# Context tokens first: their recurrence moved under the modulation, the latent recurrence under the context tiles' expert gathers

### Which function is being tuned?

```python
def _rglru_mixer(h_ctx, h_lat, w_in, conv_w, conv_b, gate_w, gate_b, lam, w_out, need_ctx):
    def branches(h):
        gate, xr = jnp.split(h @ w_in, 2, axis=-1)
        return jax.nn.gelu(gate, approximate=False), _dwconv_centred(xr, conv_w, conv_b)

    gate_c, x_c = branches(h_ctx)
    gate_l, x_l = branches(h_lat)
    ys_c, ys_l = [], []
    for d in range(2):
        a_c, b_c = _rglru_coeffs(x_c, gate_w[d], gate_b[d], lam[d])
        a_l, b_l = _rglru_coeffs(x_l, gate_w[d], gate_b[d], lam[d])
        ...
        h_c = _linear_scan(a_c, b_c, jnp.zeros_like(b_c[:, 0]))
        h_l = _linear_scan(a_l, b_l, h_c[:, -1])
        ...
    y_l = ((ys_l[0] + ys_l[1]).astype(h_lat.dtype) * gate_l) @ w_out
    y_c = (((ys_c[0] + ys_c[1]).astype(h_ctx.dtype) * gate_c) @ w_out) if need_ctx else None
    return y_c, y_l

def _peer(h, w_q, sub_keys, u_tab, v_tab):
        ...
        u = jnp.take(u_tab, idx, axis=0)
        act = jax.nn.gelu(jnp.einsum('chkd,cd->chk', u, hc).astype(F32), approximate=False)
        w = (g * act).astype(hc.dtype)
        return jnp.einsum('chk,chkd->cd', w, jnp.take(v_tab, idx, axis=0))

def reference(...):
    for i in range(DEPTH):
        sh1, sc1, g1, sh2, sc2, g2 = _modulation(c, mod_w[i], mod_b[i])
        csh1, csc1, cg1, csh2, csc2, cg2 = _modulation(c_ctx, mod_w[i], mod_b[i])
        h_lat = x * (1.0 + sc1) + sh1
        h_ctx = ctx * (1.0 + csc1) + csh1
        ...
        x = _post_norm(x, g1 * y_lat, ln_g[i, 0], ln_b[i, 0])
        f_lat = _peer((x * (1.0 + sc2) + sh2).reshape(-1, d), peer_w_q[i], peer_sub_keys[i], peer_u[i], peer_v[i])
        x = _post_norm(x, g2 * f_lat.reshape(x.shape), ln_g[i, 1], ln_b[i, 1])
        ...
    return x
```

### What does the change do?

`modulation`, `lru_mixer` and layer 0's `post_mixer` are replaced by two stages. `front` loads the modulation weights in 24 pieces of 2 MB; their matmuls write two columns each at output partitions 0, 32, 64 and 96 of one bank. After the first four pieces the context tokens' recurrence begins, one chunk in seven steps, with two more pieces of modulation in each chunk; the context's output projection and norm follow. `peer_context` gathers for the two context tiles and puts one piece of the latent tokens' work after each of the 128 batches on VectorE, ScalarE and TensorE: queries and scores of heads 3 to 7, transposes, the latent recurrence, output projection, norm. Layer 0's `peer` then has four tiles instead of six. The recurrence works in 10 chunks of 128 channels throughout, without the way through DRAM; its gate weights are laid out as up to three 128x128 blocks per chunk (28 in all, for each of 2 directions and 2 gates). No VectorE share of the modulation remains. `layout` arranges the weights on the host to match. The rest of the program is unchanged.

```diff
-def modulation(nc, a, mod, x):
...
+class Recurrence:
...
+    def tensor(self, pe):
...
+        def gates(c, d):
+            if d == 0:
+                pe.wait_ge(self.gate_in[c % W], (c // W + 1) * 16)
+                pe.wait_ge(self.conv_done, min(c + 2, NC))
+            if c or d:
+                pe.wait_ge(self.tanh_done, 2 * c + d)
+            for part, out in ((0, self.pr), (1, self.pi)):
+                for m, other in enumerate(near(c)):
+                    last = nc.tensor.matmul(out, self.gate_w[c % W][:, m, d, part, :], self.xc[other % 4],
+                                            start=m == 0, stop=m == len(near(c)) - 1)
+            last.then_inc(self.gates_ps, 1)
+        for c in range(STEPS):
+            if c < NC:
+                pe.wait_ge(self.x_in[c % W], (c // W + 1) * 16)
+                if c:
+                    pe.wait_ge(self.conv_done, c)
+                project(self.px, self.xw[c % W], range(0, 4))
+            yield
+            if c < NC:
+                project(self.px, self.xw[c % W], range(4, KC)).then_inc(self.x_ps, 1)
+            yield
+            if c >= 2:
+                gates(c - 2, 1)
+            yield
+            if c < NC:
+                pe.wait_ge(self.g_in[c % W], (c // W + 1) * 16)
+                if c:
+                    pe.wait_ge(self.gelu_done, c)
+                project(self.pg, self.gw[c % W], range(0, 3))
+            yield
+            if c < NC:
+                project(self.pg, self.gw[c % W], range(3, 6))
+            yield
+            if c < NC:
+                project(self.pg, self.gw[c % W], range(6, KC)).then_inc(self.g_ps, 1)
+            yield
+            if 1 <= c <= NC:
+                gates(c - 1, 0)
+            yield
+    def scalar(self, act):
+        nc, carry = self.nc, self.carry
+        def decays(c, d):
+            n = 2 * c + d
+            act.wait_ge(self.gates_ps, n + 1)
+            if c:
+                act.wait_ge(self.scan_done, n - 1)
+                if d:
+                    act.wait_ge(self.y_done, c)
...
+            nc.scalar.activation(self.tr[d], self.pr, ACT.Tanh, scale=0.5, bias=bias[:, 0:1])
+            nc.scalar.activation(self.ti[d], self.pi, ACT.Tanh, scale=0.5, bias=bias[:, 1:2]).then_inc(self.tanh_done, 1)
+            act.wait_ge(self.tanh_done, n + 1)
+            once, minus, twice = (carry.decay[:, c, d, j:j + 1] for j in range(3))
+            nc.scalar.activation(self.av[d], self.tr[d], ACT.Exp, scale=once, bias=once)
+            nc.scalar.activation(self.a2[d], self.tr[d], ACT.Exp, scale=twice, bias=twice)
+            nc.scalar.activation(self.tr[d], self.tr[d], ACT.Tanh, scale=minus, bias=minus).then_inc(self.dec_done, 1)
+        def roots(c):
+            for d in range(2):
+                act.wait_ge(self.v_done, 2 * c + d + 1)
+                nc.scalar.activation(self.a2[d], self.a2[d], ACT.Sqrt, scale=0.25).then_inc(self.root_done, 1)
+        def gate(c):
+            act.wait_ge(self.g_ps, c + 1)
+            nc.scalar.activation(self.y[:, c, :], self.pg, ACT.Gelu).then_inc(self.gelu_done, 1)
+        for c in range(STEPS):
+            if c >= 2:
+                decays(c - 2, 0)
+            yield
+            yield
+            yield
+            if c >= 2:
+                decays(c - 2, 1)
+            yield
+            yield
+            if c >= 2:
+                roots(c - 2)
+            yield
+            if c < NC:
+                gate(c)
+            yield
+    def vector(self, dve):
...
+        for c in range(STEPS + 1):
+            if c >= 3:
+                scan(c - 3, 1)
+            yield
+            if c >= 3:
+                finish(c - 3)
+            if c == STEPS:
+                return
+            if c >= 2:
+                driven(c - 2, 0)
+            yield
+            if c < NC:
+                convolve(c, 0)
+            yield
+            if c < NC:
+                convolve(c, 1)
+            yield
+            if c >= 2:
+                driven(c - 2, 1)
+            yield
+            yield
+            if c >= 2:
+                scan(c - 2, 0)
+            yield
...
+def front(nc, a, mod, x, ident, carry):
+    GROUPS, LANES, PAIRS = DEPTH * MOD // (4 * HALF), 4, KC // 2
+    NBUF, WORK = 5, 4096
+    lane = [slice(32 * j, 32 * j + 2) for j in range(LANES)]
+    with Stage(nc, "front") as s:
+        ps = s.ps("ps", [P, 8, HALF])
+        lru = Recurrence(s, nc, a, carry.region, ps, CTX, True, carry, False)
+        silu = s.sb("silu", [P, KC, 2])
+        work = s.sb("work", [P, NBUF * WORK])
+        wbuf = [work[:, u * WORK:(u + 1) * WORK].rearrange("p (j k n) -> p j k n", j=LANES, k=2) for u in range(NBUF)]
...
+                for n in range(4):
+                    load_mod(n)
+                sp.dma_start(x[:, 0:CTX_TILES, :], a["ctx"].rearrange("(t p) d -> p t d", p=P)).then_inc(ctx_in, 16)
+                sp.dma_start(carry.cols[:], a["lru_cols"]).then_inc(cols_in, 16)
+                lru.load_x(sp, 0)
+                lru.load_g(sp, 0)
+                load_mod(4)
+                lru.load_x(sp, 1)
+                lru.load_gate(sp, 0)
+                lru.load_g(sp, 1)
+                for c in range(NC):
+                    load_mod(5 + 2 * c)
+                    load_mod(6 + 2 * c)
+                    if c + 1 < NC:
+                        lru.load_gate(sp, c + 1)
+                    if c + 2 < NC:
+                        lru.load_x(sp, c + 2)
+                        lru.load_g(sp, c + 2)
+                    if c == 5:
+                        sp.dma_start(x[:, CTX_TILES:, :], a["x"].rearrange("(t p) d -> p t d", p=P)).then_inc(x_in, 16)
+                sp.wait_ge(pair_done, GROUPS * PAIRS)
+                sp.dma_start(wo, a["lru_w_out"].rearrange("(k p) n -> p k n", p=P)).then_inc(wo_in, 16)
...
+                sp.wait_ge(x_in, 16)
...
+                def mod_pair(n):
+                    g, p = divmod(n, PAIRS)
+                    if p == 0 and g >= 2:
+                        pe.wait_ge(row_done, (g - 1) * LANES)
+                    pe.wait_ge(w_in[n % NBUF], (n // NBUF + 1) * 16)
+                    for k in range(2):
+                        for j in range(LANES):
+                            last = nc.tensor.matmul(ps[lane[j], 4 + g % 2, :], silu[:, 2 * p + k, :], wbuf[n % NBUF][:, j, k, :],
+                                                    start=p == 0 and k == 0, stop=p == PAIRS - 1 and k == 1)
+                    last.then_inc(pair_done, 1)
+                for n in range(PAIRS):
+                    mod_pair(n)
...
+                pe.wait_ge(hT_done, 2)
+                n = PAIRS
+                for slot, _ in enumerate(lru.tensor(pe)):
+                    if slot % SLOTS == 5 and n < GROUPS * PAIRS:
+                        mod_pair(n)
+                        mod_pair(n + 1)
+                        n += 2
+                pe.wait_ge(wo_in, 16)
+                for t in range(CTX_TILES):
+                    pe.wait_ge(row_done, GROUPS * LANES)
+                    for h in range(2):
+                        for k in range(NC):
+                            if t == 0 and h == 0:
+                                pe.wait_ge(lru.y_done, k + 1)
+                            last = nc.tensor.matmul(out_bank(t)[:, h, :], lru.y[:, k, t * P:(t + 1) * P],
+                                                    wo[:, k, h * HALF:(h + 1) * HALF], start=k == 0, stop=k == NC - 1)
+                    last.then_inc(o_ps, 1)
...
+                for slot, _ in enumerate(lru.vector(dve)):
+                    c = slot // SLOTS
+                    if slot % SLOTS == 0 and c % 2 == 0 and 2 <= c <= 2 * (GROUPS - 1):
+                        add_rows(c // 2)
...
-def lru_mixer(nc, a, mod, projected, mixed, x, ident, wo):
...
+def peer_context(nc, a, mod, h2, h2T, x, ident, carry):
+    T = CTX_TILES
+    LT = TILES - CTX_TILES
+    N = T * PH
+    NJ = TOPK // BATCH
+    EARLY = 3
+    Q_SLOTS, TURN_SLOTS = 2 * (PH - EARLY) + 1, 4
+    SCALED = Q_SLOTS + TURN_SLOTS
+    with Stage(nc, "both") as s:
+        acc = s.ps("acc", [P, 2, 2, HALF])
+        side = s.ps("side", [P, 4, HALF])
+        lru = Recurrence(s, nc, a, carry.region, side, SEQ, False, carry, True)
...
+                def load_wq(h):
+                    if h >= EARLY:
+                        sp.wait_ge(q_ps, h - EARLY + 1)
+                    sp.dma_start(wq[h % 3], a["peer_wq"][0, h]).then_inc(wq_in[h % 3], 16)
...
+                lru.load_gate(sp, 0)
+                sp.wait_ge(q_ps, PH)
+                lru.load_x(sp, 0)
+                lru.load_g(sp, 0)
+                for c in range(1, NC):
+                    lru.load_x(sp, c)
+                    lru.load_g(sp, c)
...
+                    if c >= 2:
+                        lru.load_gate(sp, c - 1)
+                lru.load_gate(sp, NC - 1)
...
+                beside = background()
+                for g in range(N):
+                    u, t, more = g % 2, g // PH, g + 2 < N
```

(157 more changed lines are left out.)

810 lines of the change are left out of this document (526 added, 284 removed).

### What did one profiled run look like?

How to read it: one execution, slowest core, us unless ns; L and a number is a source line. 1 busy time by engine, 2 the same in 40 slices (tenths; PEclk the granted TensorE clock), 3 DMA queues, 4 the chain that set the end, 5 groups by cost and what they waited for, 6 DMA issues and landing times. The chain is left out here.

```text
span 4455.1 us, 35275 instructions
## 1 busy us (share of the span) xinstructions
PE 3661.3 (82%) x9360; PEld 1726.0 (39%) x9360; DVE 3042.5 (68%) x7091; ACT 1297.5 (29%) x3040; POOL 1518.3 (34%) x1380
## 2 busy tenths in 40 slices
PE   8899678888888888888887778886888888888776
PEld 1355244433443443443343334444433333333332
DVE  6488646777777777777777764634777777777775
ACT  0188412222222222222222221331222222222221
POOL 0011003444444444444444440001444444444443
PEclk9899789999999999999999999998999999999999
DMA  9434248999999999999999992115999999999998
GB/s 409 159 108 143 91 160 354 404 402 404 408 411 404 418 401 405 391 408 403 407 407 406 421 413 91 62 50 232 360 410 411 400 405 404 406 407 404 411 418 349
DMA packets 227200, 1509.78 MB, mean 339 GB/s; under 512 B 24980, under 2 KB 37604, under 8 KB 56420
## 3 DMA queue, kind: packets, MB, share of 16 engines
q0 software_dynamic: 191616, 1368.48, 75.6%
q1 hardware_dynamic: 33864, 135.29, 7.9%
q10 hardware_dynamic: 1536, 3.93, 0.3%
HBM read 1481.03 MB, written 26.57 MB: 338 GB/s over the span
## 5 line engine op out<-in xcount | busy, mean ns | idle before, releaser
L1532 PE MATMUL peer_acc<-peer_ring,peer_diag 128*128 128x512 f32 x5120 | 2496.8, 637 | 592.9 <-ACT peer_diag L1410 592.3
L1279 POOL DMA_INDIRECT peer_ring<-in_uv,peer_idx x1280 | 1466.0, 1145 | 1945.3 <-PE peer_acc L1532 1532.5
L1329 DVE SCALAR_TENSOR_TENSOR peer_ring<-peer_ring,peer_h2b 128x1024 f32<-128x1024 f32 x1280 | 1547.4, 1224 | 541.1 <-DMA peer_ring<-in_uv,peer_idx 526.2
L1532 PEld LDWEIGHTS peer_acc<-peer_ring,peer_diag 128*128 128x128 f32 x5120 | 1002.5, 203 | 1918.9 <-issue 1099.5
L1403 ACT ACTIVATE peer_gelu<-peer_dots 128x2 f32<-128x2 f32 x640 | 130.4, 204 | 1941.1 <-DVE peer_ring L1329 1940.4
L1410 ACT ACTIVATE peer_diag<-eye_sb,peer_weight 128x128 f32<-128x128 f32 x1280 | 444.0, 394 | 146.5 <-DVE peer_weight L1348 144.9
L1488 PE MATMUL peer_scorer<-peer_wq,peer_h2Tb 128*128 128x256 f32 x1280 | 307.0, 386 | 27.8 <-DMA peer_keys<-in_sub_keys 27.8
L1488 PEld LDWEIGHTS peer_scorer<-peer_wq,peer_h2Tb 128*128 128x128 f32 x1280 | 247.2, 194 | 121.1 <-issue 93.5
L1348 DVE TENSOR_TENSOR peer_weight<-peer_gelu,peer_share 128x2 f32<-128x2 f32 x640 | 103.2, 161 | 261.1 <-ACT peer_gelu L1403 261.1
L435 PE MATMUL lru_ps<-lru_hT,lru_wx 128*128 128x512 f32 (+1 forms) x640 | 213.3, 489 | 1.2 <-ACT lru_hT L325 1.2
L1099 PE MATMUL post_ps<-out_w,post_mt 128*128 128x512 f32 x368 | 164.4, 607 | 32.2 <-DMA post_mt<-mixed_scratch 32.2
(11 more groups left out here) (164 smaller groups left out, 2612.2 us busy)
## 6 DMA issues: line engine op xcount, KB each, us to landing
mod_w<-in_mod_w SPq DMA_DIRECT2D x24, 2048.0 KB, 15.9
peer_ring<-in_uv,peer_idx POOLq DMA_INDIRECT x1280, 10.3
peer_wq<-in_peer_wq SPq DMA_DIRECT2D x16, 1024.0 KB, 14.3
lru_wx<-in_w_in SPq DMA_DIRECT2D x10, 1024.0 KB, 4.8
projected_scratch<-lru_h POOLq DMA_DIRECT2D x20, 384.0 KB, 2.6
out_w<-in_lru_w_out SPq DMA_DIRECT2D x1, 5120.0 KB, 21.8
h_scratch<-post_h2b POOLq DMA_DIRECT2D x10, 512.0 KB, 2.9
h2T_scratch<-post_h2Tb POOLq DMA_DIRECT2D x10, 512.0 KB, 2.9
```

Source lines behind the costliest of these rows:

```text
L1279: pool.indirect_dma_start(out=ring[:, k % RING, :], out_offset=None, in_=a["uv"], in_offset=bass.IndirectOffsetOnAxis(ap=idx[u][:, k:k + 1 ...
L1329: nc.vector.scalar_tensor_tensor(row, row, 1.0, h2b[tu][:], ALU.mult, ALU.mult, accum_out=dots[u][:, k:k + 1]).then_inc(dot_done, 1)
L1532: last = nc.tensor.matmul(acc[:, t % 2, h, :], diag[:, k % RING, :], ring[:, k % RING, D + h * HALF:D + (h + 1) * HALF], start=g % PH == 0 ...
```

### How fast was the old version?

| what | value |
|---|---|
| time, median of 3 runs | 4452.28 us (4450.27 to 4452.31) |
| the profiled execution: its own time / its span | 4456.76 us / 4455.1 us |
| PE busy | 3661.3 us (82%), 9360 instructions |
| VectorE (DVE) busy | 3042.5 us (68%) |
| ScalarE (ACT) busy | 1297.5 us (29%) |
| GpSimd (POOL) busy | 1518.3 us (34%) |
| queue of the gathers | 1368.48 MB, 75.6% of the 16 DMA engines' span |
| granted TensorE clock, mean | 0.935 |

### What happened to the run time?

The kernel needs nearly the same time, 0.2% more.

The changed kernel took 4461.31 us (median of 20 runs, 4448.12 to 4474.11), the kernel before 4451.74 us on the same chips; the ratio is 1.002, 95% interval 1.0011 to 1.0029. The profiled execution took 4455.84 us, with a span of 4454.1 us. The forecast was 4387 us.

A forecast was written before the change was run, and what follows sets the result against it. TensorE was taken to set the pace in front and context gathers; 295 + 947 + 1353 = 2595 us against 2660 before, 65 less, giving 4387 us, range 4290 to 4480.

The forecast's parts named there:

- front stage: Before the first context gather: 295 us, from TensorE's 215 with loading (202) under it, plus unshared first load, last projection and norms.
- context gathers: Layer 0's two context tiles with the latent recurrence: 947 us, TensorE setting the pace with 849 us of work.
- latent gathers: Layer 0's four latent tiles after the context gathers: 45 + 4 x 327 = 1353 us.
- The four 2-column matmuls side by side: Front's modulation: matmuls at four output partitions run concurrently, TensorE perhaps 215 us instead of 330; chance 3 in 4.
- 53 us for engines waiting on each other: Context gathers: 53 us for engines awaiting each other's pieces and the last norm, beside 45 to start.
- The queueing behind tanh, exp and table loads: Latent recurrence's 84 slots: small ScalarE and VectorE steps queue, 2 us more each (168); slower overall had chance 0.15.
- Layer 1: The layer after layer 0: claimed unchanged, so it adds nothing to the forecast difference.

### Why was the prediction wrong?

**What was forecast.** 65 us less than before, from three terms: a front stage of 295 us, 947 us for the context gathers with the latent recurrence among them, 1353 us for the latent gathers. The measured 4461.31 us are 0.2% more than before (ratio 1.002, 1.0011 to 1.0029): within the range of 4290 to 4480 us, but on the other side of no change.

**The step that failed: the front stage.** It was taken to take 295 us: TensorE's 215 us as its limit (the loading of 75 MB came to 202), everything else under them but 80 us for the first load, the last projection and the norms. The first context gather came at 368 us where 305 followed from the forecast: 63 us late, as much as the whole forecast gain. Neither limit acted: between 80 and 270 us the DMA engines were 0.60 busy and TensorE worked 135 of 190 us. The sync queue issues loads in the order written. The load of a chunk's gate weights stands in it ahead of the next modulation weights, and waits until TensorE is through the gates of an older chunk, which it computes only three steps before it wants those modulation weights; one of every two pieces of them was issued some 4 us before TensorE wanted it. The queue stood eight times in that wait, 174.9 us in all. TensorE waited 54.6 us for modulation weights, a chunk took about 24 us, and with these pauses the mean granted clock was 0.86, between its two levels of 1.2 and 2.4 GHz. With the modulation loads issued one chunk earlier and nothing else changed, a chunk took 15.8 us, the granted clock was 0.99, the first gather came at 303 us, and the kernel took 4399.03 us against 4458.76 of the kernel before beside it, ratio 0.9871 (0.9849 to 0.9892). The forecast was a first gather at 305 us and a ratio of 4387 / 4452.28 = 0.9853, which lies in that interval. This order of loads is the main cause of the missing gain, shown by that run.

**The four 2-column matmuls side by side: right.** The forecast gave this 3 in 4. 192 of them took 62.9 us, 0.33 us each with their slow starts, against 0.89 us before; unhindered, 16 take 3.61 us, 0.23 each. The Trainium skill, "TensorE: Matmul & The Clock Gate", Part 3, states that matmuls whose outputs start at partitions 32j run concurrently; this case's trace agrees. At 0.89 us each they would have taken 171 us, 108 more, and TensorE stood waiting for their weights for only 73 us; so by this estimate the front stage would have been longer still.

**The context gathers: 947 us forecast, 970 measured; the size nearly right, the reason half right.** The stretch meant is that from the first context gather to the first latent one. TensorE's work in it was summed at 849 us and measured at 842, which is in part luck: a gather matmul was priced at 0.89 us and took 0.96 (489.7 us for 512); the gates were counted as 112 matmuls, from 28 blocks of weights, and are 104, from 26; and neighbouring records overlap, so that the groups of the trace add up to 871 us. TensorE was called the pace setter, with 53 us for engines waiting on each other. The runs show that TensorE's work and ScalarE's place in the chain both count. With 120 of the latent projections' matmuls left out, 107 us at the forecast's price, the stretch fell by only 17 us: TensorE was busy only 74 us less, as the matmuls that were left ran at a granted clock of 0.93 instead of 0.95 and took longer, and it was idle 57 us more. With 64 gate matmuls left out (57 us) it fell by 38 us. With the identity in place of tanh, exp and sqrt, which takes away 54 table loads and leaves all matmuls, it fell by 34 us, and TensorE was then busy 397 of the 400 us from 550 to 950. The same stretch differed by 9 us between two kernels that had it alike. Gate matmuls weigh more than projections; the waits in the trace suggest why, as ScalarE's decays, and behind them the gathers' gelu, wait for gates, but no run isolates it. The queueing behind tanh, exp and table loads was named as the strongest way to end slower, at 2 us a batch; it is there, but starting, waiting and ending took 970 - 842 = 128 us where 98 had been allowed, not 168 more. With projections short and the identity together the stretch fell by 54 us, about the sum of both, though two bounds close together had been expected to give 75 to 100. What sets the 45 us that seven batches (one chunk of the latent recurrence) then still take was read from the trace (gates, decays, gelu, weights, routing, dot products, diagonals in one ring) and was not isolated by a run. With VectorE's wait for gelu moved behind its other pieces and nothing left out, the stretch grew by 21 us and the kernel took 4481.79 us, ratio 1.0075: that wait alone was not a cost to be saved.

**The latent gathers: right, slightly too dear.** 1330 us from first to last gather against 1353 forecast; these 23 us happen to cancel the context stage's miss of 23. Layer 1 was rightly left out: its first post-mixer store is at 3008.18 us, 3007.63 before.

**Why the whole comes to nothing.** Forecast were gathers that start 360 us earlier and context gathers that take 293 us more. Measured, the gathers start 297 us earlier, the two context tiles' gathers take 316 us more (970 instead of 654), and the latent ones 21 less. The 316 us can be told apart by a sum, which no run tests. TensorE was already 271 of 327 us busy per tile, so two tiles had 112 us to spare, and the latent projections, gates and outputs put 309 us of matmuls there (145.5 + 92.5 + 71.3): 197 us more than there was room for. Another 54 go by between the last context gather at 1283.92 us and the first latent one at 1337.48, a pause that six tiles in one stage did not have. The rest, some 65 us, would be the start among the first queries and the waits between engines. The sum is rough, as the run with 107 us fewer matmuls won only 17 us. The last 10 us between the medians cannot be placed: the profiled pair has spans of 4455.1 us before and 4454.1 after, so it does not show them.

### What carries over to other kernels?

When two streams of loads share one queue, look at what each waits for: one load that waits for late work holds back all that are written behind it, and a stage can then be bound by neither the DMA engines nor the engines that compute. That was 65 us here. Sum the work of every engine before calling something hidden, and then follow the short steps that feed the saturated engine: where such a step stands behind another stream's wait, leaving out work elsewhere gives little back. A long stretch in which no engine and no DMA share comes much above 0.7, as in the front stage here, calls for a look at the order of instructions before their amount; here two loads moved ahead mended it.

### What did the runs show of the hardware?

Four f32 matmuls of 2 columns into output partitions 0, 32, 64 and 96 ran almost fully in parallel: with the loads in time, 32 records (16 matmuls) took 3.61 us, 0.23 us each, against 0.87 for one full 512-column matmul in an unbroken run (20 of them in 17.33 us in the post mixer of the kernel before). After pauses of 6 to 8 us 16 such records took 3.28 to 3.60 us instead of 1.90. Where TensorE was busy 381 of 400 us, leaving out 107 us of matmuls won 17 us; between 700 and 800 us its busy time fell from 94.55 to 83.71 us and the granted clock from 0.98 to 0.91.
